# A third SBUF place for the up-projection blocks of a product-key expert layer

## The chip, the core and the metric

The kernel runs on one core of a Trainium2 chip. The metric is the device time of one execution in microseconds (us); the time of a kernel is the median of several executions. The core has a matrix engine (PE; its weight loads stand in the profile as PEld), VectorE (DVE), ScalarE (ACT), GpSimd (POOL) and SyncE (SP), and 16 DMA engines that all transfers share. Each engine runs its own instructions in order and meets the others only at semaphores.

## What is computed

One layer: a normalised input goes through two mixers (a linear recurrence and a forgetting attention), then through PEER, a product-key retrieval over 128 x 128 single-neuron experts. Only PEER matters here:

```python
def peer(h, w_q, subkeys, u_tab, v_tab):          # 1024 tokens, D = 1024
    ...                                           # top 16 of 128 keys twice, top 16 of the pairs
    def block(args):
        xb, eb, gb = args                         # tokens, their 128 experts, their gates
        pre = einsum('td,tkd->tk', xb, u_tab[eb])
        act = jax.nn.gelu(pre) * gb
        return einsum('tk,tkd->td', act, v_tab[eb])
```

`u_tab` and `v_tab` have 16384 rows of 1024 float32 values, 64 MB each.

## The kernel before

**Two ways to the same sum.** The tokens are eight tiles of 128. For five of them (640 tokens) the kernel computes `gelu(u . x)` of every expert with PE and multiplies by a gate that is zero for the experts that were not picked ("dense"). For the other three tiles the picked rows of u and v are gathered, one row for each of the 128 tokens at a time (128 x 1024 float32, 512 KB a gather), and DVE multiplies and sums them.

**The up phase** is `experts_up`. The dense part runs over 128 chunks `c` of 128 experts. For a chunk, a block of u (128 x 1024 float32, 512 KB, `peer_u_turned[c]`) is loaded into `u[c % U_RING]`; ACT rounds it to fp32r (`high`, L1763, tile `wq_then_uT_hi`); POOL (chunks up to 41 and the last four) or DVE (the others) makes the remainder (`low`, L1832 or L1930, `wq_then_uT_lo`); PE multiplies high by both halves of the tokens and low by the high half of them: 48 matmuls of 320 columns, in two halves of 24 (L1729, `expert_pre`). ACT applies gelu (L1777) and SP stores the 320 KB of activations to DRAM (L1683).

Time is counted in quarters of a chunk, `q`. In each quarter every engine also does a share of other work, by a fixed pacing: from quarter 166 on, 160 groups of gates are spread over the experts (ACT L1787 and L1795, DVE L1940, PE L1717, ACT L1770), and after every eighth group SP stores a 2 MB block of gates (L1689; the last one ACT stores at L1813). POOL issues the gathers (L1843) into seven places `rows[k % 7]`, so gather `k` waits until DVE has used row `k - 7` (L1863; L1875 for the first 48 rows of v).

**The order on SP's queue**, which issues all loads and stores of this phase but the gathers, is written out:

```python
def load(c):
    if c >= U_RING:
        wait_low(sp, c - U_RING)              # the block that lay there has been used
    sp.dma_start(u[c % U_RING], d.peer_u_turned[c]).then_inc(u_in[c % U_RING], 16)

for c in range(NK - ACT_STORES):              # 124 chunks
    if c + U_RING < NK:
        load(c + U_RING)
    sp.wait_ge(act_done, 2 * c + 2)           # both gelus of chunk c
    sp.dma_start(d.acts[c], ...)              # then the gate stores that fall in this chunk
```

Since SP waits for the gelus of chunk `c - 1` before it comes to `load(c + 2)`, that load leaves about when PE starts chunk `c`. On ACT, `high(c + 1)` stands ahead of the other work of chunk `c`, and waits there for the load; everything else of ACT in that chunk is behind it. The blocks 0 and 1 are loaded at the end of the phase before (`score`).

At the end of `experts_up` SP issues the first loads of the next phase: blocks of v (`load_v`), activations (`load_acts`) and gates (`load_gates`) of `experts_down`, mixed with the last two loads of u.

**The down phase**, `experts_down`, multiplies activations by gates, and PE multiplies the product by v (L2224); POOL gathers the remaining rows of v (L2094) and DVE adds them (L2167).

Of the kernel before, what the change touches and what calls it, by code (L numbers as in the profile page):

```python
# [13 lines left out]
P = 128  # L14
# [292 lines left out]
def recur(nc, d, m, sem):  # L307
# [13 lines left out]
    with ExitStack() as own_memory:  # L321
# [17 lines left out]
        gate_made, gate_read = sem("gate_made"), sem("gate_read")  # L339
        low_done = sem("w_lo_by_pool")  # L340
        ones_set, forget_done, decay_done = sem("ones_set"), sem("forget_done"), sem("decay_done")
        m.v_turned, m.v_kept = sem("v_turned"), sem("v_kept")
        conv_done, tanh_done, decayed = sem("conv_done"), sem("tanh_done"), sem("decayed")
        fraction_done, root_done, lru_done = sem("fraction_done"), sem("root_done"), sem("lru_done")

# [1220 lines left out]

U_RING = 2

def experts_up(nc, d, m, sem):
# [50 lines left out]
    with ExitStack() as own_memory:  # L1623
        sb = lambda n, s, t=F32: own_memory.enter_context(nc.sbuf_tensor(n, s, t))
        ps = lambda n, s: own_memory.enter_context(nc.psum_tensor(n, s, F32))
        u = [m.wq[:, 0], m.wq[:, 1]]
        uhi, ulo = m.wq_hi, m.wq_lo
        act_out = sb("expert_acts", [P, 2, DENSE])
        first_hot = sb("first_hot", [P, SLOTS, GROUP, NK])
# [16 lines left out]
        spread_ps = ps("spread_ps", [P, 2, GROUP, NK])  # L1646
        route_ps = ps("route_ps", [P, 3, P])

        u_in, uhi_done, ulo_pool, ulo_dve = m.u_in, m.uhi_done, m.ulo_pool, sem("u_lo_by_dve")
        pre_done, act_done = sem("pre_done"), sem("expert_act_done")  # L1650
        act_stored, y_of_rows_in = m.act_stored, m.y_of_rows_in
        hot_done, apart_done, gates_hot = sem("hot_done"), sem("second_apart"), sem("gates_hot")
# [18 lines left out]
        with nc.Block() as block:  # L1671
            @block.sync
            def _(sp):
                def load(c):
                    if c >= U_RING:
                        wait_low(sp, c - U_RING)
                    sp.dma_start(u[c % U_RING], d.peer_u_turned[c]).then_inc(u_in[c % U_RING], 16)

                for c in range(NK - ACT_STORES):
                    if c + U_RING < NK:  # L1680
                        load(c + U_RING)
                    sp.wait_ge(act_done, 2 * c + 2)
                    sp.dma_start(d.acts[c], act_out[:, c % 2]).then_inc(act_stored[c % 2], 16)  # L1683
                    for q in range(4 * c, 4 * c + 4):
                        for g in groups_at(q):
                            if (g + 1) % PART == 0:
                                part = g // PART
                                sp.wait_ge(spread_read, g + 1)
                                sp.dma_start(d.gates[part].rearrange("p e t -> p (e t)"),  # L1689
                                             spread[:, part % 2].rearrange("p e t -> p (e t)")  # L1690
                                             ).then_inc(spread_stored[part % 2], 16)
                    if c == 1:
                        sp.dma_start(m.y_first[:], d.x2[0:P, :]).then_inc(y_of_rows_in, 16)
                for x in range(2):
                    load(NK - ACT_STORES + U_RING + x)
                    load_v(sp, d, m, x)
                    if x:
                        sp.wait_ge(spread_stored[0], 16 * (ALL // PART // 2))
                        for y in range(2):
                            load_acts(sp, d, m, y)  # L1700
                load_gates(sp, d, m, 0, slice(0, ALL // PART - 1))
                sp.wait_ge(spread_stored[1], 16 * (ALL // PART // 2))
                load_gates(sp, d, m, 0, slice(ALL // PART - 1, ALL // PART))
                load_acts(sp, d, m, 2)
                load_v(sp, d, m, 2)
                load_acts(sp, d, m, 3)
                load_gates(sp, d, m, 1)
# [47 lines left out]
            @block.scalar  # L1755
            def _(act):
                A = nc.scalar.activation

                def high(c):
                    act.wait_ge(u_in[c % U_RING], 16 * (c // U_RING + 1))  # L1760
                    if c >= 2:
                        act.wait_ge(pre_done, 2 * c - 2)
                    A(uhi[:, c % 2], u[c % U_RING], ACT.Copy).then_inc(uhi_done, 1)  # L1763

                def spread_out(g):
                    part, col = divmod(g, PART)
                    act.wait_ge(spread_done, g + 1)
                    if col == 0 and part >= 2:
                        act.wait_ge(spread_stored[part % 2], 16 * (part // 2))
                    A(spread[:, part % 2, :, col * GROUP:(col + 1) * GROUP],  # L1770
                      spread_ps[:, g % 2].rearrange("p t e -> p e t"), ACT.Copy).then_inc(spread_read, 1)

                def gelu(c, half):
                    act.wait_ge(pre_done, 2 * c + half + 1)
                    if half == 0 and c >= 2:
                        act.wait_ge(act_stored[c % 2], 16 * (c // 2))
                    A(act_out[:, c % 2, half * WIDTH:(half + 1) * WIDTH], pre[:, (2 * c + half) % 4, 0:WIDTH],  # L1777
                      ACT.Gelu_apprx_tanh).then_inc(act_done, 1)

                def distance(g):  # L1780
                    i, first = g // GROUPS, g % GROUPS * GROUP
                    if first == 0:
                        act.wait_ge(routeT_done, 2 * i + 2)
                    if g >= SLOTS:
                        act.wait_ge(spread_done, g - SLOTS + 1)
                    for j in range(GROUP):
                        last = A(second[:, g % SLOTS, j], m.iota[:], ACT.Abs,  # L1787
                                 bias=minus[:, i % 2, 0, first + j:first + j + 1])
                    last.then_inc(apart_done, 1)

                def gate(g):
                    i, first = g // GROUPS, g % GROUPS * GROUP
                    act.wait_ge(apart_done, g + 1)
                    for j in range(GROUP):
                        last = A(second[:, g % SLOTS, j], second[:, g % SLOTS, j], ACT.Relu,  # L1795
                                 scale=minus[:, i % 2, 1, first + j:first + j + 1],
                                 bias=routeT[:, i % 2, 2, first + j:first + j + 1])
                    last.then_inc(gates_hot, 1)

                for q in range(QUARTERS):  # L1800
                    c = q // 4
                    if q % 4 == 0 and c + 1 < NK:
                        high(c + 1)
                    if q % 2 == 1:
                        gelu(c, q % 4 // 2)
                    if q % 4 == 3 and c >= NK - ACT_STORES:
                        act.wait_ge(act_done, 2 * c + 2)
                        act.dma_start(d.acts[c], act_out[:, c % 2]).then_inc(act_stored[c % 2], 16)
                    for g in groups_at(q):
                        spread_out(g)  # L1810
                        if g == ALL - 1:
                            act.wait_ge(spread_read, ALL)
                            act.dma_start(d.gates[g // PART].rearrange("p e t -> p (e t)"),  # L1813
                                          spread[:, g // PART % 2].rearrange("p e t -> p (e t)")
                                          ).then_inc(spread_stored[g // PART % 2], 16)
                    for g in hots_at(q):
                        distance(g)
                    for g in gates_at(q):
                        gate(g)
                    if q == KEYS_FROM - 2:  # L1820
                        act.wait_ge(shifted, 1)
                        A(m.pair_val[:], below_top, ACT.Exp).then_inc(exp_done, 1)
                    for f in range(F):
                        if q == min(dots_end[f] + 2, QUARTERS - 1):
                            act.wait_ge(row_used, P * (f + 1))
                            A(dots[:, f], dots[:, f], ACT.Gelu_apprx_tanh).then_inc(dots_read, 1)

            @block.gpsimd
            def _(pool):
                def low(c):  # L1830
                    pool.wait_ge(uhi_done, c + 1)
                    pool.tensor_tensor(ulo[:, c % 2], u[c % U_RING], uhi[:, c % 2].bitcast(F32), ALU.subtract  # L1832
                                       ).then_inc(ulo_pool, 1)

                def fetch(k):
# [18 lines left out]
            def _(dve):  # L1854
# [72 lines left out]

                def low(c):
                    dve.wait_ge(uhi_done, c + 1)
                    v.tensor_tensor(ulo[:, c % 2], u[c % U_RING], uhi[:, c % 2].bitcast(F32), ALU.subtract  # L1930
                                    ).then_inc(ulo_dve, 1)

                def hot_group(g):
# [311 lines left out]
def hybrid_block(nc, args, stop=None):  # L2245
# [22 lines left out]
    with ExitStack() as memory:  # L2268
        def sem(name):
            return memory.enter_context(nc.semaphore(name))  # L2270
# [19 lines left out]
        with ExitStack() as groups:  # L2290
# [45 lines left out]
            h2_rows_part = ExitStack()  # L2336
            m.h2_of_rows = sb(h2_rows_part, "h2T_of_row_tiles", [P, 2, KT, F * P], F32R, side="right")
            m.wq_in = [sem("wq_in0"), sem("wq_in1")]
            m.u_in = [sem(f"u_in{b}") for b in range(U_RING)]
            m.uhi_done, m.ulo_pool = sem("u_hi_done"), sem("u_lo_by_pool")  # L2340
            m.wq_hi_done, m.wq_lo_done = sem("wq_hi_done"), sem("wq_lo_done")
            mix_out(nc, d, m, sem)
# [95 lines left out]
```

## Time and profile before

| | |
|---|---|
| time, median of 3 executions | 2778.24 us (2774.32 to 2781.14) |
| the profiled execution: own time | 2773.48 us |
| its span, first to last instruction | 2771.7 us |
| PE / PEld busy | 97% / 86% of the span |
| DVE / ACT / POOL busy | 84% / 45% / 53% |
| DMA | 762.67 MB, mean 275 GB/s |
| up phase (first to last matmul of L1729) | 805 to 1872 us |

Lines of a profile are read so: an engine, a line of the kernel, an operation, the tile that it writes and the tiles that it reads. "Idle before" is the time that the engine stood still ahead of an instruction, and behind the arrow stands what ended it.
### The profile page before, as it was taken

The page shows a single profiled execution, that of the slowest core. Times are in us where ns is not written, and L with a number is a line of the kernel's source. Part 1 is how long each engine was busy: PE and PEld are TensorE (multiplying, and loading weights), DVE is VectorE, ACT ScalarE, POOL GpSimd, SP SyncE. Part 2 cuts the span into 40 slices and gives each one's busy share as a digit, 9 for nine tenths or more (in the row PEclk, how much of TensorE's full clock was granted, in tenths as well). Part 3 has the DMA queues.
Part 4 walks back from the last instruction along what each step waited for, and adds up shares of the span by engine and source line. Part 5 has one row for each costly group of instructions (what it writes and reads, how often), then busy time and mean ns, then how long its engine had stood idle before and what let it go on. Part 6 is the DMA issues. An engine that isn't in the chain of part 4 may idle for free. (4 is left out here: it accounts for less than half of the span.)

```text
span 2771.7 us, 40166 instructions
## 1 busy us (share of the span) xinstructions
PE 2686.2 (97%) x14987; PEld 2379.1 (86%) x14987; DVE 2326.1 (84%) x4092; ACT 1259.3 (45%) x2551; POOL 1458.9 (53%) x937
## 2 busy tenths in 40 slices
PE   7999899989999999999999999998999999999998
PEld 6777666679999999999999999997888888788887
DVE  4197797449989999888888797777999999999997
ACT  4244443223322224888898888863222222222222
POOL 1022321014248876666676666663657666666662
PEclk9999899999999999999999999999999999999999
DMA  4110101233248886999999999999999999999995
GB/s 119 46 38 23 61 1 34 81 93 101 66 152 299 301 300 228 362 395 379 391 383 397 378 386 397 388 378 369 382 390 376 391 384 391 383 391 385 388 380 219
DMA packets 332131, 762.67 MB, mean 275 GB/s; under 512 B 23248, under 2 KB 158416, under 8 KB 329376
## 3 DMA queue, kind: packets, MB, share of 16 engines
q0 software_dynamic: 111104, 403.02, 38.7%
q1 hardware_dynamic: 220112, 353.67, 35.9%
q10 hardware_dynamic: 720, 3.41, 0.3%
q8 instruction: 119, 1.95, 0.3%
q14 instruction: 76, 0.62, 0.1%
HBM read 667.73 MB, written 92.27 MB: 274 GB/s over the span
## 5 line engine op out<-in xcount | busy, mean ns | idle before, releaser
L2094 POOL DMA_INDIRECT v_rows<-in_peer_v,row_numbers x336 | 539.1, 1604 | 324.8 <-DVE y_rest L2167 176.1
L1729 PE MATMUL expert_pre<-h2T,wq_then_uT_hi 128*128 128x320 f32 x4096 | 670.9, 313 | 15.5 <-ACT wq_then_uT_hi L1763 12.8
L1843 POOL DMA_INDIRECT u_rows<-in_peer_u,row_numbers x384 | 548.3, 1428 | 247.4 <-DVE row_weights L1863 163.1
L1729 PEld LDWEIGHTS expert_pre<-h2T,wq_then_uT_hi 128*128 128x128 f32 x4096 | 610.0, 188 | 18.5 <-issue 18.4
L2224 PE MATMUL expert_out<-v_hi,w_hi 128*128 128x512 f32 x1280 | 501.0, 391 | 14.0 <-DVE w_lo L2145 14.0
L1863 DVE CUSTOM_DVE_ANT_0 u_rows<-u_rows,h_rows_kept 128x1024 f32<-128x1024 f32 x384 | 494.3, 1318 | 21.8 <-DMA u_rows<-in_peer_u,row_numbers 21.1
L2224 PE MATMUL expert_out<-v_lo,w_hi 128*128 128x512 f32 x1280 | 500.3, 391 | 0.0
L2224 PE MATMUL expert_out<-v_hi,w_lo 128*128 128x512 f32 x1280 | 499.9, 391 | 0.0
L1729 PE MATMUL expert_pre<-h2T,wq_then_uT_lo 128*128 128x320 f32 x2048 | 342.5, 309 | 0.6 <-POOL wq_then_uT_lo L1832 0.6
L2167 DVE SCALAR_TENSOR_TENSOR y_rest<-v_rows,row_weights,y_rest 128x1024 f32<-128x1024 f32 x256 | 327.2, 1283 | 17.8 <-DMA v_rows<-in_peer_v,row_numbers 17.4
L1729 PEld LDWEIGHTS expert_pre<-h2T,wq_then_uT_lo 128*128 128x128 f32 x2048 | 310.7, 188 | 1.3 <-POOL wq_then_uT_lo L1832 0.8
L2224 PEld LDWEIGHTS expert_out<-v_hi,w_hi 128*128 128x128 f32 x1280 | 241.5, 189 | 66.6 <-DVE w_lo L2145 16.3
L2224 PEld LDWEIGHTS expert_out<-v_hi,w_lo 128*128 128x128 f32 x1280 | 241.7, 189 | 50.6
L2114 ACT ACTIVATE w_hi<-pick_memory 128x640 fp32r<-128x640 f32 x128 | 94.6, 739 | 418.9 <-DVE pick_memory L2138 411.1
L2224 PEld LDWEIGHTS expert_out<-v_lo,w_hi 128*128 128x128 f32 x1280 | 241.6, 189 | 50.1
L1795 ACT ACTIVATE gated_second_hot<-gated_second_hot,routeT,minus_second_and_gate 128x128 f32<-128x128 f32 x640 | 265.9, 503 | 0.2
L2112 ACT ACTIVATE v_hi<-pick_memory 128x1024 fp32r<-128x1024 f32 x128 | 134.9, 1054 | 219.0 <-PE expert_out L2224 102.5
L1787 ACT ACTIVATE gated_second_hot<-iota,minus_second_and_gate 128x128 f32<-128x128 f32 x640 | 206.0, 409 | 0.0
L1777 ACT ACTIVATE expert_acts<-expert_pre 128x320 f32<-128x320 f32 x256 | 111.5, 436 | 202.4 <-PE expert_pre L1729 170.3
L1763 ACT ACTIVATE wq_then_uT_hi<-wq_then_u 128x1024 fp32r<-128x1024 f32 x127 | 134.9, 1062 | 120.6 <-DMA wq_then_u<-in_peer_u_turned 119.0
L1930 DVE TENSOR_TENSOR wq_then_uT_lo<-wq_then_u,wq_then_uT_hi 128x1024 fp32r<-128x1024 f32 x82 | 100.5, 1225 | 97.8 <-ACT wq_then_uT_hi L1763 91.2
L2151 DVE TENSOR_TENSOR v_lo<-pick_memory,v_hi 128x1024 fp32r<-128x1024 f32 x128 | 156.5, 1222 | 17.6 <-ACT v_hi L2112 17.6
(345 smaller groups left out, 4131.2 us busy)
## 6 DMA issues: line engine op xcount, KB each, us to landing
wq_then_u<-in_peer_u_turned SPq DMA_DIRECT2D x128, 512.0 KB
pick_memory<-in_peer_v SPq DMA_DIRECT2D x128, 512.0 KB
pick_memory<-acts_dram SPq DMA_DIRECT2D x128, 320.0 KB
acts_dram<-expert_acts SPq DMA_DIRECT2D x124, 320.0 KB
pick_memory<-gates_dram SPq DMA_DIRECT2D x31, 1280.0 KB
gates_dram<-pick_memory SPq DMA_DIRECT2D x19, 2048.0 KB
wq_then_u<-in_peer_wq SPq DMA_DIRECT2D x32, 512.0 KB, 4.0
w_in_columns<-in_w_in SPq DMA_DIRECT2D x20, 512.0 KB, 4.0
```

The costliest lines, as they stand in the source:

```text
L1729: last = nc.tensor.matmul(pre[:, (2 * c + half) % 4, 0:WIDTH], part[:, c % 2, k], m.h2T[:, t, k, HALVES[half]], start=n == 0, stop=n == le ...
L1763: A(uhi[:, c % 2], u[c % U_RING], ACT.Copy).then_inc(uhi_done, 1)
L1777: A(act_out[:, c % 2, half * WIDTH:(half + 1) * WIDTH], pre[:, (2 * c + half) % 4, 0:WIDTH], ACT.Gelu_apprx_tanh).then_inc(act_done, 1)
L1787: last = A(second[:, g % SLOTS, j], m.iota[:], ACT.Abs, bias=minus[:, i % 2, 0, first + j:first + j + 1])
L1795: last = A(second[:, g % SLOTS, j], second[:, g % SLOTS, j], ACT.Relu, scale=minus[:, i % 2, 1, first + j:first + j + 1], bias=routeT[:, i ...
L1843: pool.indirect_dma_start(rows[:, k % RING], None, table, bass.IndirectOffsetOnAxis(ap=m.row_of[:, f, slot:slot + 1], axis=0)).then_inc(fe ...
L1863: v.tensor_tensor_reduce(out=rows[:, k % RING], in0=rows[:, k % RING], in1=m.h2_kept[:, f], scale=1.0, scalar=0.0, op0=ALU.mult, op1=ALU.a ...
L2094: pool.indirect_dma_start(rows[:, k % ROW_RING], None, d.peer_v, bass.IndirectOffsetOnAxis(ap=m.row_of[:, f, slot:slot + 1], axis=0)).then ...
L2112: nc.scalar.activation(vhi[:, n % 2, c], vt[x % V_RING], ACT.Copy).then_inc(vhi_done, 1)
L2151: v.tensor_tensor(vlo[:, n % 2, c], vt[x % V_RING], vhi[:, n % 2, c].bitcast(F32), ALU.subtract).then_inc(vlo_done, 1)
L2167: v.scalar_tensor_tensor(out=m.y_of(f), in0=rows[:, k % ROW_RING], scalar=m.row_weight[:, f, slot:slot + 1], in1=m.y_of(f), op0=ALU.mult, ...
L2224: last = nc.tensor.matmul(out[:, bank], a[:, n % 2, c, tokens], e[:, n % 2, c, cols], start=opens and c == 0 and k == 0, stop=closes and c ...
```

## The change

`U_RING` becomes 3. The third place is a new SBUF tile, `third_u`, of 128 x 1024 float32; its loads are counted on a semaphore that was used in an earlier phase, from the value that it has reached. Block 2 is loaded at the start of `experts_up`, without a wait; in the loop SP then comes to `load(c + 3)` where it came to `load(c + 2)`. At the end of the phase one load of u is left (127) where there were two.

```diff
-U_RING = 2
+U_RING = 3
...
-        u = [m.wq[:, 0], m.wq[:, 1]]
+        u = [m.wq[:, 0], m.wq[:, 1], sb("third_u", [P, KT, P])]
...
-        u_in, uhi_done, ulo_pool, ulo_dve = m.u_in, m.uhi_done, m.ulo_pool, sem("u_lo_by_dve")
+        u_in = [Counted(m.u_in[0], 0), Counted(m.u_in[1], 0), Counted(m.v_turned, d.FH // 2)]
+        uhi_done, ulo_pool, ulo_dve = m.uhi_done, m.ulo_pool, sem("u_lo_by_dve")
...
                 def load(c):
                     if c >= U_RING:
                         wait_low(sp, c - U_RING)
-                    sp.dma_start(u[c % U_RING], d.peer_u_turned[c]).then_inc(u_in[c % U_RING], 16)
-
+                    sp.dma_start(u[c % U_RING][:], d.peer_u_turned[c]).then_inc(u_in[c % U_RING].semaphore, 16)
+
+                load(2)
                 for c in range(NK - ACT_STORES):
                     if c + U_RING < NK:
                         load(c + U_RING)
...
                 for x in range(2):
-                    load(NK - ACT_STORES + U_RING + x)
+                    if NK - ACT_STORES + U_RING + x < NK:
+                        load(NK - ACT_STORES + U_RING + x)
                     load_v(sp, d, m, x)
...
                 def high(c):
-                    act.wait_ge(u_in[c % U_RING], 16 * (c // U_RING + 1))
+                    u_in[c % U_RING].wait(act, 16 * (c // U_RING + 1))
...
-            m.u_in = [sem(f"u_in{b}") for b in range(U_RING)]
+            m.u_in = [sem("u_in0"), sem("u_in1")]
```

The rest of the diff writes `[:]` behind `u[c % U_RING]` in `high` and both `low`, and renames the semaphore.

## Rows read from the trace of the kernel before

**Rows 1.** The page: busy time, share of the span and instructions by engine

```profile
PE 2686.2 (97%) x14987; PEld 2379.1 (86%) x14987; DVE 2326.1 (84%) x4092; ACT 1259.3 (45%) x2551; POOL 1458.9 (53%) x937
```

**Rows 2.** Stretches: length, busy time (instructions) of each engine, clock, DMA share, GB/s

```profile
805.00:1100.00 295.00, 293.54 (x2001) 293.30 (x2002) 287.90 (x987) 84.75 (x135) 232.42 (x134) 1.00 0.82 282
1100.00:1850.00 750.00, 737.51 (x5300) 733.88 (x5300) 634.98 (x915) 646.46 (x1688) 489.61 (x339) 1.00 1.00 385
1850.00:1882.00 32.00, 22.60 (x145) 21.59 (x144) 17.74 (x13) 8.01 (x14) 10.49 (x6) 0.90 1.04 371
2000.00:2771.00 771.00, 760.15 (x3342) 627.63 (x3340) 728.27 (x763) 196.31 (x236) 474.13 (x298) 0.99 1.01 371
```

**Rows 3.** Waits, 1100 to 1850 us: who for whom, us in total, times, longest

```profile
POOL u_rows L1843 <- DVE row_weights L1863: 169.1, 102, 7.7
ACT wq_then_uT_hi L1763 <- DMA wq_then_u<-in_peer_u_turned: 96.3, 21, 7.0
DVE wq_then_uT_lo L1930 <- ACT wq_then_uT_hi L1763: 91.2, 47, 6.6
...
DVE u_rows L1863 <- DMA u_rows<-in_peer_u,row_numbers: 16.4, 12, 3.4
...
PE expert_pre L1729 <- ACT wq_then_uT_hi L1763: 11.5, 8, 2.5
...
PE expert_pre L1729 <- POOL wq_then_uT_lo L1832: 0.6, 1, 0.6
```

**Rows 4.** Waits, 1850 to 1882 us

```profile
DVE y_first L1875 <- DMA u_rows<-in_peer_v,row_numbers: 10.3, 5, 4.2
...
PE expert_out L2224 <- DVE w_lo L2145: 8.1, 1, 8.1
...
PEld expert_pre L1729 <- issue: 1.5, 1, 1.5
PE expert_pre L1729 <- ACT wq_then_uT_hi L1763: 1.3, 1, 1.3
```

**Rows 5.** Timeline, one late load: start, us, engine and line, idle before in brackets

```profile
1254.40 0.55 SPq L1689 DMA_DIRECT2D gates_dram<-pick_memory  x1
1254.99 0.49 SPq L1677 DMA_DIRECT2D wq_then_u<-in_peer_u_turned  x1
...
1263.00 0.87 SPq L1677 DMA_DIRECT2D wq_then_u<-in_peer_u_turned  x1
...
1265.89 1.23 DVE L1863 CUSTOM_DVE_ANT_0 u_rows<-u_rows,h_rows_kept 128x1024 f32<-128x1024 f32 x1 [2.38 <-DMA u_rows<-in_peer_u,row_numbers]
...
1271.10 1.06 ACT L1763 ACTIVATE wq_then_uT_hi<-wq_then_u 128x1024 fp32r<-128x1024 f32 x1 [6.46 <-DMA wq_then_u<-in_peer_u_turned]
...
1272.30 2.58 PE L1729 MATMUL expert_pre<-h2T,wq_then_uT_hi 128*128 128x320 f32 x16 [2.23 <-ACT wq_then_uT_hi L1763]
```

**Rows 6.** SP's own waits, 1100 to 1850 us

```profile
SPq L1683 <- ACT expert_acts L1777: 577.2, 74, 13.7
SPq L1677 <- DVE wq_then_uT_lo L1930: 0.6, 1, 0.6
```

**Rows 7.** Line 1763 from 1100 to 1850 us: count, duration, first and last start

```profile
L1763 ACT ACTIVATE wq_then_uT_hi<-wq_then_u x83: 1047/1061/1110, 1105.2 to 1845.6; 128x1024 fp32r<-128x1024 f32 x83
```

**Rows 8.** Shorter stretches of the up phase, columns as in Rows 2

```profile
1530.00:1540.00 10.00, 7.53 (x43) 7.30 (x42) 6.66 (x12) 7.75 (x21) 2.31 (x2) 0.83 0.96 373
...
1175.00:1250.00 75.00, 75.00 (x546) 75.00 (x545) 63.20 (x101) 64.92 (x169) 49.96 (x36) 1.00 1.00 389
...
1325.00:1400.00 75.00, 72.88 (x525) 72.26 (x524) 64.97 (x102) 63.28 (x166) 49.27 (x36) 1.00 1.00 393
```

**Rows 9.** Timeline of SP at the end of the up phase

```profile
1852.83 1.16 SPq L1996 DMA_DIRECT2D pick_memory<-acts_dram  x2
1854.03 18.89 SPq L1981 DMA_DIRECT2D pick_memory<-gates_dram  x2
1872.96 0.43 SPq L1996 DMA_DIRECT2D pick_memory<-acts_dram  x1
```

More of the change, by code:

```diff
@@ L341, in recur @@
         ones_set, forget_done, decay_done = sem("ones_set"), sem("forget_done"), sem("decay_done")
-        m.v_turned, m.v_kept = sem("v_turned"), sem("v_kept")
+        m.v_turned, m.v_kept = sem("v_turned_then_u_in2"), sem("v_kept")
         conv_done, tanh_done, decayed = sem("conv_done"), sem("tanh_done"), sem("decayed")
@@ L1759, in high @@
                 def high(c):
-                    act.wait_ge(u_in[c % U_RING], 16 * (c // U_RING + 1))
+                    u_in[c % U_RING].wait(act, 16 * (c // U_RING + 1))
                     if c >= 2:
                         act.wait_ge(pre_done, 2 * c - 2)
-                    A(uhi[:, c % 2], u[c % U_RING], ACT.Copy).then_inc(uhi_done, 1)
+                    A(uhi[:, c % 2], u[c % U_RING][:], ACT.Copy).then_inc(uhi_done, 1)
                 def spread_out(g):
@@ L1831, in low @@
                     pool.wait_ge(uhi_done, c + 1)
-                    pool.tensor_tensor(ulo[:, c % 2], u[c % U_RING], uhi[:, c % 2].bitcast(F32), ALU.subtract
+                    pool.tensor_tensor(ulo[:, c % 2], u[c % U_RING][:], uhi[:, c % 2].bitcast(F32), ALU.subtract
                                        ).then_inc(ulo_pool, 1)
@@ L1929, in low @@
                     dve.wait_ge(uhi_done, c + 1)
-                    v.tensor_tensor(ulo[:, c % 2], u[c % U_RING], uhi[:, c % 2].bitcast(F32), ALU.subtract
+                    v.tensor_tensor(ulo[:, c % 2], u[c % U_RING][:], uhi[:, c % 2].bitcast(F32), ALU.subtract
                                     ).then_inc(ulo_dve, 1)
```

## Prediction

> **What bounds the kernel now.** I began with the page. PE is busy for 97% of the span [rows 1], so what can still be won is what PE loses, and the change touches one phase only. I therefore asked for a table of stretches: the up phase in two parts, its end, and the down phase [rows 2]. Until 1100 us PE loses 295 - 293.54 = 1.5 us with the DMA engines at 0.82. From 1100 to 1850 us, when the gates are spread as well, PE loses 750 - 737.51 = 12.5 us, its weight loads show 750 - 733.88 = 16.1 us of holes, and the DMA share is 1.00 at 385 GB/s. The down phase (PE 760 of 771 us) has none of the changed loads.
>
> Then the waits of that stretch [rows 3]. The reader is to see a chain: ACT stands 96.3 us in all before `high`, waiting for a block of u; DVE stands 91.2 us before `low` because `high` is late; PE itself stands only 11.5 us, in 8 places, because ACT had room to be late. In the next stretch PE waits once more, 1.3 us [rows 4]. Nearly all of PE's 12.5 us is thus the late loads: the other wait that carries a name of this phase is 0.6 us for POOL's `low`.
>
> A timeline shows how a load comes late [rows 5]. SP stores 2 MB of gates at 1254.4 us and issues a block of u behind it at 1255.0. ACT gets it at 1271.1, 16.1 us after the issue, having stood 6.5 us; PE then stands 2.2 us. DVE has meanwhile waited 2.4 us for a gathered row, so the gathers suffer from the same burst.
>
> Last, SP's own waits [rows 6]: 577.2 us for the gelus of a chunk and 0.6 us for a place of u. Read alone, this says that places are not short. But the load that SP reaches after the gelus of chunk c - 1 is, by the order written out, the one for chunk c + `U_RING`. A third place turns that from c + 2 into c + 3, and this is what makes the load sooner.
>
> **The change part by part.** *The pitch.* ACT's `high` starts 83 times from 1105.2 to 1845.6 us [rows 7]: 740.4 / 82 = 9.03 us a chunk. Each load of u is issued that much sooner against its use.
>
> *What goes.* ACT's longest wait for a load is 7.0 us [rows 3], under 9.03, so with unchanged time to landing all of ACT's 96.3 us goes, and with it DVE's 91.2 us and PE's waits. PE gains at least 11.5 + 1.3 = 12.8 us [rows 3, 4]. By the weight loads, which have no tail that covers a hole, the holes are 16.1 us plus 1.5 in the next stretch [rows 2, 4], 17.6 us. PE's clock also falls with the holes: in the 10 us around 1535 us PE stood 2.5 us and the granted clock was 0.83 [rows 8], a mean of its two levels, 1.2 and 2.4 GHz, so 0.17 x 10 = 1.7 us of full clock went. Upper bound: 17.6 + 1.7 = 19.3 us. As a check, PE does 546 matmuls in 75 us where it loses nothing [rows 8]; its 5300 would then take 728 us and not 750, 22 us less; the mix of narrow and wide matmuls makes this rougher.
>
> *What stays the same.* SP issues the same transfers in the same order, only each u block is the next one. ACT, DVE, POOL and PE run the same instructions; the semaphore taken over is waited on like the old one. The block loaded at the start falls where DMA is at 0.82 and PE loses 1.5 us in 295 [rows 2]: nothing, and 0.52 MB / 282 GB/s = 1.9 us at most if it stood in PE's way.
>
> *What moves at the end.* With one load of u left there, SP no longer waits for `low` of chunk 125 before the second block of v, two blocks of activations and most of the first gates, which it issues from 1852.8 us [rows 9]. They can leave a chunk sooner. That gains nothing: SP then stands at the store of the last gates in any case (18.9 us, until 1873) [rows 9]. It can cost: they carry 0.52 + 2 x 0.33 + 1.2 = 2.4 MB, 2.4 / 385 = 6.2 us of all the DMA engines, and DVE already waits 10.3 us there for its last rows [rows 4]. As SP ends the phase at about the same time as DVE, and the bytes before that end are the same in either order, I take 0; 6.2 is the other end. The 8.1 us in which PE waits for the first products of the down phase [rows 4] stays.
>
> *What the freed time asks of DMA.* 385 GB/s x 750 us = 289 MB, 3.48 MB a chunk. At 728 us for the stretch that must be 397 GB/s. The rows show 389 GB/s over 75 us with PE at full pace, and 393 GB/s over another 75 us [rows 8]. At 393 the stretch takes 289 / 0.393 = 735 us, 15 less; at 389 it takes 742, 8 less. Both were reached with ACT and DVE still stopping and so holding gathers back, so neither is a proven ceiling; I take the higher, 15 us.
>
> *What is late next.* The gathers. POOL holds back for a used place 169.1 us [rows 3], so a DVE that doesn't stop asks for rows sooner, and the bursts of gates are still there. DVE waits 16.4 us in 12 places for rows now. It is busy 635 of 750 us, 7.65 us of a chunk; at full pace (728 / 83 = 8.77) it has 1.1 us of room a chunk, some 4.9 us between two of the 19 stores of gates. A few row waits will pass through to PE: I take 2 us off.
>
> **The sum.** 15 - 2 = 13 us. The profiled execution took 2773.5 us (span 2771.7 and 1.8 around it) and would take 2760.5. It lies 4.8 us under the median of 2778.2; measured against the median the forecast is 2778.2 - 13 = 2765 us. Its own range goes from 2758 (19.3 and rounding) to 2769.9, beyond which the gain is under 0.3% (8.3 us). That is about what a measurement of this kernel can tell from no change.
>
> **The rivals.**
>
> *The wait moves to the gathered rows.* The DMA share is 1.00, and blocks that come sooner take turns that gathers had. If 389 GB/s is what DMA can hold with this mix, the gain is 8 us less the 2 for rows: 2772 us. For it: the share, and the row waits in [rows 5]. Against it: PE lost nothing in the stretch at 389, and the down phase runs at a share of 1.04 just after the change of phase [rows 2], so 1.00 isn't the end of the scale.
>
> *DMA has nothing left.* If 385 GB/s is the ceiling, 289 MB take 750 us in any order, and every microsecond that ACT stops waiting DVE waits for rows: 2778 us. The Trainium skill ("DMA: Bandwidth & Descriptors", Specifications) puts HBM's limit for one core at about 358 GB/s. By that rule DMA would be over its limit already and the gain 0; the trace has 385 GB/s over 750 us [rows 2], so the measurement speaks against it. The skill's page "HBM Reference" (Specifications) gives about 425 GB/s for a core that streams alone; an estimate from that page is 289 / 0.425 = 680 us, by which DMA would not bind here. No row shows that rate.
>
> *Slower: `low` and the spread come late.* Today ACT's stop during a burst also stops SP, which waits for the gelus. With the change SP goes on and puts another store of activations and another block of u, 0.33 + 0.52 MB, into each burst: 0.85 MB / 385 GB/s = 2.2 us that the gathers, and DVE behind them, come later. DVE's `low`, which PE needs in the middle of the chunk, stands in line behind the row. If all of it reached PE at each of 19 stores it would cost 42 us, less the 17 won: 2778 + 25 = 2803 us. It decides once DVE falls back more per burst than the 4.9 us that it can make up. Now it is 16.4 / 12 = 1.4 us a wait, so 1.4 + 2.2 = 3.6: under the point, but not far. The Trainium skill (the same DMA page, "Queues, rings and completion order") says that a DMA engine goes round the queues that have work, packet by packet; this trace names no packet's turn, and by the rule SP's earlier loads would slow gathers and not wait behind them.
>
> *The loads don't come sooner.* If the store of gates ahead of a load on SP's queue sets its landing and not its issue, the block is late still. It speaks against it that the shifted block has a whole pitch of 9.03 us in hand and the longest wait is 7.0: 2778 us only if landings also grow by more than 2 us.
>
> **Chances.** Forecast 0.59; wait moves to rows 0.25; DMA full 0.05; loads not sooner 0.03; slower 0.08. Faster by over 0.3%: 0.59. Within 0.3%: 0.25 + 0.05 + 0.03 = 0.33. Slower: 0.08. The range for 8 in 10 reaches from 2757 us (19.3 us gained, and a microsecond or two for the spread of the executions) to 2779 us, which takes in the cases without gain and leaves out the slower one and some of the tails.
>
> **What would show each step.** ACT's waits for `wq_then_u` from 1100 us on fall from 96 us to a few; DVE's waits for `high` change into waits for PE's pace or for rows. PE's waits for `high` are gone, and the granted clock has no dip before the end of the up phase. DMA goes from 385 to about 393 GB/s in that stretch, and `high` comes every 8.85 us. The down phase keeps its length. I am wrong if DVE's waits for rows grow by as much as ACT's shrink and PE's waits now name `wq_then_uT_lo` or `first_hot` (the rows, or the slower case), if the phase ends no sooner though PE's waits are gone (the end's extra loads), or if ACT still waits for blocks.

## The result and the profile after

The changed kernel took 2750.50 us (median of 6 runs, 2748.08 to 2752.79) where the kernel before took 2775.24 us (median of 6, 2771.29 to 2781.14): a ratio of 0.9916 with an interval of 0.9905 to 0.9927, 24.7 us less. That is outside the range of 2757 to 2779 us, on its fast side. The profiled execution took 2751.19 us, its span is 2749.4 us, 22.3 less than before.

In the page, the line of PE answers to [rows 1]. The group under it is that of PE's matmuls with `high`: busy and mean ns, then idle time before them. The only idle time left there is 2.3 us, at the start of the phase.

```profile
PE 2680.8 (98%) x14987; PEld 2375.2 (86%) x14987; DVE 2325.4 (85%) x4092; ACT 1271.9 (46%) x2551; POOL 1439.9 (52%) x937
...
L1732 PE MATMUL expert_pre<-h2T,wq_then_uT_hi 128*128 128x320 f32 x4096 | 669.3, 312 | 2.3 <-PEq L1411 2.3
```

The table of stretches of the changed kernel, columns as in [rows 2], with a short stretch below:

```profile
805.00:1100.00 295.00, 292.55 (x1994) 292.31 (x1995) 283.55 (x987) 82.39 (x134) 228.33 (x134) 1.00 0.82 283
1100.00:1850.00 750.00, 750.00 (x5424) 749.99 (x5423) 651.31 (x922) 665.00 (x1695) 482.63 (x344) 1.00 1.01 396
1850.00:1882.00 32.00, 27.62 (x124) 23.05 (x123) 20.67 (x25) 14.19 (x18) 7.24 (x5) 0.95 1.04 376
2000.00:2749.00 749.00, 737.83 (x3242) 607.12 (x3240) 706.03 (x739) 192.37 (x231) 461.88 (x288) 1.00 1.00 370
1350.00:1400.00 50.00, 50.00 (x365) 50.00 (x364) 41.30 (x66) 45.14 (x117) 29.66 (x25) 1.00 1.02 410
```

Between 1100 and 1850 us PE has no hole any more: 750.00 of 750 us, and 5424 matmuls in place of 5300. The weight loads, the stricter witness, show 749.99. DMA carries 396 GB/s in place of 385 at nearly the same share (1.01), and 410 GB/s in one 50 us stretch.

The waits of that stretch answer to [rows 3] (who for whom, us in total, times, longest):

```profile
POOL u_rows L1846 <- DVE row_weights L1866: 172.9, 131, 4.3
DVE wq_then_uT_lo L1933 <- ACT wq_then_uT_hi L1766: 69.2, 50, 3.1
...
ACT pick_memory L1773 <- PE spread_ps L1720: 58.7, 93, 1.9
...
ACT expert_acts L1780 <- PE expert_pre L1732: 21.3, 46, 3.1
DVE u_rows L1866 <- DMA u_rows<-in_peer_u,row_numbers: 17.2, 26, 1.3
DVE y_first L1878 <- DMA u_rows<-in_peer_v,row_numbers: 10.1, 9, 2.8
```

ACT's 96.3 us of waits for blocks of u are gone without a remainder. So are PE's waits for `high`. DVE's waits for `high` are 69.2 us still, none over 3.1 us: ACT itself now waits for PE (58.7 us for the spread gates and 21.3 for the gelus) and reaches `high` at PE's pace. DVE's waits for rows are 17.2 + 10.1 = 27.3 us. Before they were 16.4 in this stretch and 10.3 behind it, 26.7 in all [rows 3, 4]; they have hardly changed, but the phase now ends sooner, so that the last of them fall ahead of 1850 us. None came through to PE.

The same burst of gates as in [rows 5], now in the timeline of the changed kernel (start, us, engine and line):

```profile
1254.26 0.43 SPq L1691 DMA_DIRECT2D gates_dram<-pick_memory  x1
1254.73 0.52 SPq L1678 DMA_DIRECT2D third_u<-in_peer_u_turned  x1
...
1273.11 1.05 ACT L1766 ACTIVATE wq_then_uT_hi<-third_u 128x1024 fp32r<-128x1024 f32 x1
```

The block behind the store of gates goes into the third place, and ACT begins its `high` 18.4 us after the issue without having stood, where it stood 6.46 us of 16.1 before. Line 1766 answers to [rows 7]; its two rows together (two places and the third) make 85 times:

```profile
L1766 ACT ACTIVATE wq_then_uT_hi<-wq_then_u x57: 1040/1047/1060, 1105.6 to 1840.7; 128x1024 fp32r<-128x1024 f32 x57
L1766 ACT ACTIVATE wq_then_uT_hi<-third_u x28: 1041/1046/1053, 1114.5 to 1825.7; 128x1024 fp32r<-128x1024 f32 x28
```

The pitch is (1840.7 - 1105.6) / 84 = 8.75 us where it was 9.03.

The end of the phase, in the timelines. First the kernel before: SP's load of the last part of the first gates, DVE's last row of the phase, ACT's last store, SP's last load, DVE's first work of the next phase, and the first matmul of it:

```profile
1864.09 8.83 SPq L1981 DMA_DIRECT2D pick_memory<-gates_dram  x1
...
1872.71 1.28 DVE L1875 SCALAR_TENSOR_TENSOR y_first<-u_rows,row_weights,y_first 128x1024 f32<-128x1024 f32 x1 [1.11 <-DMA u_rows<-in_peer_v,row_numbers]
...
1873.05 0.33 ACTq L1808 DMA_DIRECT2D acts_dram<-expert_acts  x1
...
1874.42 0.45 SPq L1981 DMA_DIRECT2D pick_memory<-gates_dram  x1
...
1877.61 0.82 DVE L2138 TENSOR_TENSOR pick_memory<-pick_memory 128x640 f32<-128x640 f32 x1 [3.62 <-PEq L1671]
...
1880.63 0.79 PE L2224 MATMUL expert_out<-v_hi,w_hi 128*128 128x512 f32 x1 [8.08 <-DVE w_lo L2145]
```

The changed kernel, the same six in order of time (the first one by itself):

```profile
1846.56 2.68 SPq L1984 DMA_DIRECT2D pick_memory<-gates_dram  x1
...
1849.20 1.28 DVE L1878 SCALAR_TENSOR_TENSOR y_first<-u_rows,row_weights,y_first 128x1024 f32<-128x1024 f32 x1 [0.70 <-DMA u_rows<-in_peer_v,row_numbers]
...
1850.71 0.44 SPq L1984 DMA_DIRECT2D pick_memory<-gates_dram  x1
...
1854.08 0.33 ACTq L1811 DMA_DIRECT2D acts_dram<-expert_acts  x1
...
1854.94 0.83 DVE L2141 TENSOR_TENSOR pick_memory<-pick_memory 128x640 f32<-128x640 f32 x1 [4.46 <-PEq L1672]
...
1857.96 0.50 PE L2227 MATMUL expert_out<-v_hi,w_hi 128*128 128x512 f32 x1 [4.38 <-DVE w_lo L2148]
```

Before, DVE ended its last row at 1873.99 us, 0.6 us after ACT's last store, and began the next phase 3.62 us behind that row. SP's last load left at 1874.42, after one issue that took 8.83 us by itself. In the changed kernel DVE is through with its rows 3.6 us ahead of ACT's last store, SP's issue takes 2.68 us, and the next phase begins on DVE 0.5 us behind the store. PE's wait fell from 8.1 us [rows 4] to 4.4. DVE and SP were both late before; which of the two PE waited for is settled below, from all runs.

Where the 22.3 us of the span came from: the up phase runs from 805.1 to 1872.2 us before (start of its first and last matmul) and from 805.7 to 1853.3 us after, 1067.1 against 1047.6, so -19.5. From there to the first matmul of the down phase it is 8.4 before and 4.7 after, -3.7. The phase begins 0.6 later, and the down phase is 0.4 longer. Together -22.2.

### The profile page after: what moved, and what is told of

It reads as the page before. It is cut to its first block and busy times, and to the rows that moved or that the text cites. A ratio compares the mean times of both kernels' runs of the same rounds, so it can differ in the third digit from the quotient of the medians.

```text
span 2749.4 us, 40166 instructions
## 1 busy us (share of the span) xinstructions
PE 2680.8 (98%) x14987; PEld 2375.2 (86%) x14987; DVE 2325.4 (85%) x4092; ACT 1271.9 (46%) x2551; POOL 1439.9 (52%) x937
## 5 line engine op out<-in xcount | busy, mean ns | idle before, releaser
L1846 POOL DMA_INDIRECT u_rows<-in_peer_u,row_numbers x384 | 530.6, 1382 | 245.5 <-DVE row_weights L1866 168.1
L1866 DVE CUSTOM_DVE_ANT_0 u_rows<-u_rows,h_rows_kept 128x1024 f32<-128x1024 f32 x384 | 489.9, 1302 | 27.4 <-DMA u_rows<-in_peer_u,row_numbers 26.7
L2154 DVE TENSOR_TENSOR v_lo<-pick_memory,v_hi 128x1024 fp32r<-128x1024 f32 x128 | 156.4, 1222 | 17.4 <-ACT v_hi L2115 17.4
L1720 PE MATMUL spread_ps<-gated_second_hot,first_hot 128*128 128x128 f32 x1280 | 168.3, 274 | 0.0
L108 PE MATMUL product<-hT_hi_lo,w_in_hi 128*128 128x512 f32 x640 | 157.6, 399 | 3.4 <-DVE hT_hi_lo L237 2.4
```

What stands on the lines that cost most here:

```text
L108: last = nc.tensor.matmul(to, w[:, i % 2, k], m.hh[:, part, k, cols], start=n == 0, stop=n == len(terms) - 1)
L1720: last = nc.tensor.matmul(spread_ps[:, g % 2, j], first_hot[:, g % SLOTS, j], second[:, g % SLOTS, j], start=True, stop=True)
L1846: pool.indirect_dma_start(rows[:, k % RING], None, table, bass.IndirectOffsetOnAxis(ap=m.row_of[:, f, slot:slot + 1], axis=0)).then_inc(fe ...
L1866: v.tensor_tensor_reduce(out=rows[:, k % RING], in0=rows[:, k % RING], in1=m.h2_kept[:, f], scale=1.0, scalar=0.0, op0=ALU.mult, op1=ALU.a ...
L2154: v.tensor_tensor(vlo[:, n % 2, c], vt[x % V_RING], vhi[:, n % 2, c].bitcast(F32), ALU.subtract).then_inc(vlo_done, 1)
```

## The experiments

Two questions were open. Why did the phase give all of its holes back, and is it the place, the earlier issue, or the burst that a load stands behind? And why did the end of the phase gain 3.7 us where I had forecast none?

**e1_end_held** is the changed kernel with SP held at the end of the phase as the second place had held it before:

```diff
                 for x in range(2):
                     if NK - ACT_STORES + U_RING + x < NK:
                         load(NK - ACT_STORES + U_RING + x)
+                    if x:
+                        wait_low(sp, NK - 3)
                     load_v(sp, d, m, x)
```

> The changed kernel, but SP waits again for low of chunk 125 before the second block of v, so that the first loads of the down phase leave a chunk later, as before the change. Theory A (the end is won because SP reaches its last wait and the loads behind it sooner): the up phase keeps its 19.8 us, the gap of PE between the phases goes from 4.7 back to about 8.4 us, and of the 24.7 us of the change about 21 are left. Rival B (the gap shrinks only because the up phase ends without a late block of u): the gap stays at 4.7 us and the time is that of the changed kernel.

It took 2749.45 us, ratio 0.9917 (0.9903 to 0.9932). PE's wait at the end, among the waits from 1835 us on, is unchanged:

```profile
PE expert_out L2229 <- DVE w_lo L2150: 4.4, 1, 4.4
```

That is rival B: the loads that can leave a chunk sooner are not what shortened the end.

**e8_end_late** holds SP there for the first gelu of the same chunk:

```diff
+                    if x:
+                        sp.wait_ge(act_done, 2 * (NK - 3) + 1)
                     load_v(sp, d, m, x)
```

> The changed kernel, but SP waits until half of chunk 125 is done before the second block of v, so that this block, two blocks of activations and the first gates leave about 4 us later against PE's end than in the run that held them for low of chunk 125 (there 23.1 us ahead of it, in the kernel before 20.2). Theory A (the gap is set by when SP gets its last small gate loads out, and these queue behind what it issued late): the gap goes from 4.7 to 8 us or more, the time is 3 to 7 us above the changed kernel's. Rival B (the gap shrank only because no block of u is late in the last chunk): the gap stays at 4.7 to 5 us and the time is the changed kernel's.

2751.35 us, 0.9924 (0.9908 to 0.9941). SP now issues the first gates at 1837.24 us, 10.5 us later than in the changed kernel (1826.74). Behind them it stands 4.0 us for the store of the last gates, where it stood 19.3, and is through at the same time. Its timeline (the two loads of gates with that wait in one row):

```profile
1837.24 9.43 SPq L1986 DMA_DIRECT2D pick_memory<-gates_dram  x2
...
1848.36 0.43 SPq L1986 DMA_DIRECT2D pick_memory<-gates_dram  x1
```

The wait at the end is 4.4 us again. Both holds together leave theory A of the end (the sooner SP's loads, the shorter the wait) without support.

**e2_end_alone** is the kernel before with two places, in which only the end is moved: the first loads of the down phase leave ahead of the last block of u.

```diff
+                load(NK - 2)
                 for x in range(2):
-                    load(NK - ACT_STORES + U_RING + x)
                     load_v(sp, d, m, x)
...
                 load_gates(sp, d, m, 0, slice(0, ALL // PART - 1))
+                load(NK - 1)
```

> The kernel before, with two places, but the blocks of v, activations and gates at the end are issued ahead of the last load of u. Theory A: the up phase is unchanged but for its last chunk, whose block lies behind 2.4 MB and may come up to 6 us later; the gap between the phases shrinks by 3 to 4 us; together between 4 us faster and 3 us slower. Rival B: the gap stays at 8.4 us and the time is unchanged or up to 6 us slower.

2788.14 us, 1.0049 (1.0034 to 1.0064): slower by 14 us, beyond what I had expected of either theory. Its waits from 1835 to 1900 us, SP's issue of the last block of u, the matmuls ahead of and behind PE's long wait, and two short stretches there in the table:

```profile
ACT wq_then_uT_hi L1763 <- DMA wq_then_u<-in_peer_u_turned: 17.2, 1, 17.2
PE expert_pre L1729 <- ACT wq_then_uT_hi L1763: 11.7, 1, 11.7
...
PE expert_out L2224 <- DVE w_lo L2145: 5.4, 1, 5.4
```

```profile
1854.35 17.85 SPq L1677 DMA_DIRECT2D wq_then_u<-in_peer_u_turned  x1
...
1863.15 2.51 PE L1729 MATMUL expert_pre<-h2T,wq_then_uT_hi 128*128 128x320 f32 x16
...
1878.52 4.60 PE L1729 MATMUL expert_pre<-h2T,wq_then_uT_hi 128*128 128x320 f32 x16 [11.69 <-ACT wq_then_uT_hi L1763]
```

```profile
1863.00:1866.00 3.00, 3.00 (x23) 3.00 (x22) 0.33 (x1) 0.00 (x0) 0.00 (x0) 1.00 0.98 410
1878.50:1883.00 4.50, 4.48 (x17) 4.50 (x18) 0.00 (x0) 0.53 (x2) 2.32 (x1) 0.50 1.16 311
```

One late block costs PE 11.7 us in place of 1.3 [rows 4], 10.4 more. What made it late is its issue: behind the load of gates SP stood 17.85 us in it. After PE's wait the granted clock is 0.50, the lower of its two levels, and the sixteen matmuls that took 2.51 us ahead of the wait take 4.60, so 2.1 more. PE's wait at the end falls by 2.7 us. Together 10.4 + 2.1 - 2.7 = 9.8 us of the 14.6 by which the span is longer. The rest lies in pieces of 1 to 2 us ahead of the phase, in it ahead of that wait, and in the down phase; none of these was looked into. I had left both the issue and the clock out.

**e3_order** has two places and moves only the load in the order written out: each block is asked for one chunk sooner, ahead of a chunk's stores that it stood behind before. A block still follows each burst, but one that is used a chunk later.

```diff
+                load(U_RING)
                 for c in range(NK - ACT_STORES):
-                    if c + U_RING < NK:
-                        load(c + U_RING)
+                    load(c + U_RING + 1)
                     sp.wait_ge(act_done, 2 * c + 2)
...
-                    load(NK - ACT_STORES + U_RING + x)
+                    if x:
+                        load(NK - 1)
```

> Two places, as before, but SP comes to each load of u ahead of the wait for the gelus of the chunk before and waits only for the place: some 5 us sooner, and ahead of the stores. The end of the phase is that of before. Theory A (what counts is when the load is issued against its use): ACT's waits for blocks fall from 96 us to 20 or less, PE's holes go, 14 to 20 us faster. Rival B (a place in reserve is needed, or DMA has no more to give): ACT still waits over 60 us, and the gain is under 6 us.

2750.45 us, 0.9915 (0.9901 to 0.9928), the time of the changed kernel. The stretch from 1100 us, then a timeline of SP:

```profile
1100.00:1850.00 750.00, 750.00 (x5424) 749.99 (x5423) 646.82 (x918) 662.19 (x1687) 485.60 (x343) 1.00 1.01 395
```

```profile
1250.64 0.32 SPq L1683 DMA_DIRECT2D acts_dram<-expert_acts  x1
1251.00 0.43 SPq L1689 DMA_DIRECT2D gates_dram<-pick_memory  x1
1254.39 0.33 SPq L1677 DMA_DIRECT2D wq_then_u<-in_peer_u_turned  x1
```

The load waits 3.0 us for its place (`low` of the block before it) and still leaves early enough: its `high` starts at 1269.87 us, 15.5 us behind the issue, and ACT doesn't wait for blocks at all. The third place spares SP that wait, and the time gains nothing by it.

**e4_split** has two places and the old order; each store of gates of 2 MB is cut into four of 32 partitions, one per chunk:

```diff
+                pieces = []
                 for c in range(NK - ACT_STORES):
...
-                                sp.dma_start(d.gates[part].rearrange("p e t -> p (e t)"),
...
+                                pieces += [(g // PART, slice(o, o + 32)) for o in range(0, P, 32)]
+                    for part, some in pieces[:1] if c < NK - ACT_STORES - 1 else pieces:
+                        sp.dma_start(d.gates[part, some].rearrange("p e t -> p (e t)"),
+                                     spread[some, part % 2].rearrange("p e t -> p (e t)")
+                                     ).then_inc(spread_stored[part % 2], 16)
+                    del pieces[:1]
```

> Two places, as before, but each 2 MB store of gates is cut into four of 32 partitions, one after the activations of each of four chunks. Theory A (the loads are late because they queue behind the burst on SP's queue): ACT's waits fall below 40 us and the kernel is 10 to 19 us faster. Rival B (they are late because the DMA engines are full on average): the same bytes give the same waits, about 96 us, and the time stays within 5 us of before.

2751.42 us, 0.9920 (0.9908 to 0.9933). The stretch from 1100 us:

```profile
1100.00:1850.00 750.00, 750.00 (x5424) 749.91 (x5422) 643.96 (x918) 662.48 (x1687) 484.42 (x342) 1.00 1.01 395
```

and its waits, there and at the end of the phase:

```profile
ACT wq_then_uT_hi L1766 <- DMA wq_then_u<-in_peer_u_turned: 19.7, 25, 2.2
...
PE expert_out L2227 <- DVE w_lo L2148: 7.1, 1, 7.1
```

This is theory A: without bursts two places and the late issue do. ACT waits 19.7 us, at most 2.2 at a time, and nothing reaches PE. The wait at the end stays long, 7.1 us.

**e5_four** adds a fourth place to the changed kernel:

```diff
-U_RING = 3
+U_RING = 4
-        u = [m.wq[:, 0], m.wq[:, 1], sb("third_u", [P, KT, P])]
+        u = [m.wq[:, 0], m.wq[:, 1], sb("third_u", [P, KT, P]), sb("fourth_u", [P, KT, P])]
...
                 load(2)
+                load(3)
```

> Four places, each load two chunks sooner than before. Theory A (with three places no block is late any more, so there is nothing left to win): up phase and time as in the changed kernel, within 3 us. Rival B (blocks that come sooner take turns from the gathered rows): DVE's waits for rows grow and PE begins to wait for low or first_hot, some microseconds slower than the changed kernel.

2749.03 us, 0.9911 (0.9896 to 0.9927): no difference from three places that these intervals show. PE was full already.

**e6_half_more** and **e7_more** are the changed kernel in which every second block, or every block, of activations is stored a second time, to spare memory: 0.33 MB more for each. Besides, only the counts that wait for these stores are changed. The edit for every second block (in e7_more the condition is `if True`):

```diff
                     sp.dma_start(d.acts[c], act_out[:, c % 2]).then_inc(act_stored[c % 2], 16)
+                    if c % 2 == 0:
+                        sp.dma_start(d.spare[c], act_out[:, c % 2]).then_inc(act_stored[c % 2], 16)
```

> The changed kernel, and every second block of activations is stored a second time to a spare place in DRAM: 0.16 MB more a chunk, 3.64 MB, which at PE's full pace of 8.75 us needs 416 GB/s in place of 396. Theory A (the DMA engines had room above 396 GB/s): PE loses under 10 us in the stretch from 1100 us on. Rival B (396 is about the ceiling): 3.64 MB / 396 GB/s = 9.2 us a chunk, some 37 us slower than the changed kernel.

> The changed kernel, and every block of activations is stored a second time: 0.33 MB more a chunk, 3.81 MB, 435 GB/s at PE's full pace. It should pass the ceiling in either case: the GB/s of the stretch from 1100 us on is then what the DMA engines give with this mix. Theory A: 405 to 415 GB/s, about 9.3 us a chunk, 45 us slower than the changed kernel. Rival B: 396 GB/s, 9.6 us a chunk, 70 us slower.

e6_half_more took 2757.77 us, 0.9945 (0.9927 to 0.9963); e7_more 2797.76 us, 1.0078 (1.0055 to 1.0101). The stretch from 1100 us and waits of e6_half_more:

```profile
1100.00:1850.00 750.00, 745.64 (x5383) 743.93 (x5383) 647.06 (x917) 663.90 (x1692) 496.24 (x344) 1.00 1.02 411
```

```profile
DVE u_rows L1870 <- DMA u_rows<-in_peer_u,row_numbers: 65.1, 65, 4.9
...
DVE y_first L1882 <- DMA u_rows<-in_peer_v,row_numbers: 16.4, 18, 3.2
...
PE expert_pre L1734 <- POOL wq_then_uT_lo L1839: 4.1, 3, 2.3
```

and of e7_more:

```profile
1100.00:1850.00 750.00, 727.25 (x5197) 720.80 (x5196) 626.14 (x902) 654.45 (x1668) 457.88 (x329) 1.00 1.02 412
```

```profile
DVE u_rows L1870 <- DMA u_rows<-in_peer_u,row_numbers: 100.3, 110, 3.7
...
PE expert_pre L1734 <- DVE wq_then_uT_lo L1937: 22.6, 18, 3.1
DVE y_first L1882 <- DMA u_rows<-in_peer_v,row_numbers: 16.1, 16, 3.6
```

Twice the extra stores raise the rate from 411 to 412 GB/s only, and PE pays: here is the ceiling of this mix of transfers. The changed kernel at 396 lies 4% under it, so theory A holds in both runs. Neither run has a wait of ACT for u, and what gives way is what the rivals had named, the rows, DVE's `low` behind them, and PE.

**The end of the phase over all runs.** Against the start of PE's last matmul of the phase: when DVE's last row ends; when DVE's next work, the first of the down phase, begins; how long SP's issue of the last part of the first gates takes; when SP's last load of the phase follows; and PE's wait behind it. All in us, from the timelines; e2_end_alone is left to the end.

| kernel | DVE's last row ends | DVE's next work | SP's long issue takes | SP's last load | PE's wait |
|---|---|---|---|---|---|
| e8_end_late | -4.7 | +1.7 | 3.84 | -2.4 | 4.4 |
| e5_four | -3.7 | +1.7 | 2.17 | -3.6 | 4.4 |
| the changed kernel | -2.8 | +1.7 | 2.68 | -2.6 | 4.4 |
| e1_end_held | -2.8 | +1.7 | 2.25 | -2.8 | 4.4 |
| e3_order | -1.9 | +2.2 | 2.47 | -1.1 | 4.7 |
| e6_half_more | -0.3 | +3.3 | 4.89 | +0.5 | 6.1 |
| e4_split | +0.8 | +4.4 | 6.65 | +2.1 | 7.1 |
| the kernel before | +1.8 | +5.4 | 8.83 | +2.2 | 8.1 |
| e7_more | +3.8 | +7.4 | 6.75 | +3.5 | 10.1 |

PE's wait follows DVE's last row. In the lower four DVE begins its next work 3.6 us behind that row in each, and from e6_half_more to e7_more the row and the wait both move by 4.1 us. SP's column does not fit so: e4_split and the kernel before have SP's last load at the same place and a wait that differs by 1.0 us, as DVE's rows do. In the upper four DVE has long been done; the phase ends with ACT's last store, at the same place in all, and 4.4 us is what is left. e3_order lies between: its DVE then waited for the gates to land. So the end gained 3.7 us because DVE's last row came 4.5 us sooner against PE. In the timelines POOL issued its last gather of the phase 17.0 us ahead of PE's last matmul before and 19.6 after, and DVE used it 17.4 and 15.5 us later. What makes these rows late is not separated: the extra stores do (e6_half_more, e7_more against the changed kernel), but for e4_split and the kernel before no run tells. What the 3.6 us are spent on isn't shown either. In e2_end_alone SP and DVE were through 13 us before PE, which waited for u, and PE's wait of 5.4 us at the end is not explained.

## Why the prediction was wrong

The direction and the mechanism were right. The late blocks behind the stores of gates were the whole of what PE lost, and one chunk sooner was enough, as the pitch against the longest wait (9.03 against 7.0) had said. What I had named as signs came: ACT's 96.3 us to nothing, no `high` among PE's waits, no dip of the clock, the down phase as long as it was. The first estimate, an upper bound of 19.3 us, is what the phase gave: 19.5. Two later steps took it down and one left the end of the phase out, and each was wrong. By size:

- **"What the freed time asks of DMA": 15 us, measured 19.5.** I worked out that the stretch would need 397 GB/s, and took the best rate seen over 75 us, 393, as the limit, though I had noted that ACT's and DVE's stops held it down. The changed kernel carries 396, and e6_half_more and e7_more show 411 and 412. The rates in [rows 8] were what the stopped engines asked for, not what DMA could give. A share of 1.00 beside 385 GB/s told nothing of the room: at 412 it reads 1.02, and the 1.04 that I cited against that rival stood beside 371 [rows 2].
- **"The 8.1 us in which PE waits for the first products of the down phase stays": 0, measured 3.7.** The reasoning was that SP ends the phase at about the same time as DVE, with the same bytes ahead of that end in either order. It is so that moving SP's loads of the end does nothing (e1_end_held, e8_end_late). But the wait hung on DVE's last row, and I took DVE's end as fixed: against PE's last matmul it came 4.5 us sooner, from 1.8 us behind to 2.8 ahead. I had the lines, DVE's 10.3 us of waits for its last rows [rows 4], and used them only as a possible cost. I had also read the 18.9 us of SP in [rows 9] as one wait for the last store of gates. It was a wait of 9.5 us and an issue of 8.83. The 6.2 us that I kept as the other end of that cost did not appear in the changed kernel, nor in e1_end_held or e8_end_late.
- **"What is late next": 2 us for rows, measured 0.** The waits for rows from 1100 us to the end of the phase hardly changed, 26.7 to 27.3 us. Spread over the 19 stores of gates that is 1.4 us each, under the 4.9 us that I had worked out as DVE's room, so by my own point none should have been taken off. The runs with extra stores are roughly in line with the point: e6_half_more has (65.1 + 16.4) / 19 = 4.3 us and PE loses 4.4 us in all, e7_more has 6.1 us and PE loses 22.8. Their waits, 83 and 126 in number, are no longer tied to those 19 stores, so this doesn't test it closely.

In sum 13 + 4.5 + 3.7 + 2 = 23.2, less the 1.0 us by which the phase began later and the next took longer, makes the 22.2 measured. The range failed with them: its lower end was the 19.3 us with a microsecond or two, and the end of the phase lay outside the sum altogether. Another 3.0 us lie between the median of 2778.24 that I measured against and the 2775.24 of six runs.

The rivals. The wait did not move to the rows, and `low` and the spread did not come late. Longer waits for rows, and PE waiting for `low` behind them, do appear with the extra stores, at 411 and 412 GB/s. That DMA had nothing left is refuted by 396 GB/s with PE at its pace. The Trainium skill ("DMA: Bandwidth & Descriptors", Specifications) gives about 358 GB/s for a core's HBM; these runs stand against it, with 396 GB/s over 750 us. The Trainium skill's page "HBM Reference" (Specifications) has about 425 GB/s for a core that streams alone. That figure is nearer: the most that a run here held over 750 us is 412. That the loads would not come sooner is refuted by ACT's waits for blocks, which went from 96.3 us to none.

What I had not asked is whether a place was needed. SP's wait of 0.6 us for places [rows 6] had told that it was not: e3_order gains as much with two, by the order alone, and e4_split by taking the burst away.

## What to carry to other kernels

Where a hand-written queue order puts a load behind a large store, ask first how long before its use the load is issued and what stands ahead of it in its queue: moving the issue or cutting the store gained here what a further buffer gained. A rate of DMA measured while its consumers stop is a demand, and a limit only when extra transfers no longer raise it; what an engine loses to late loads is the better estimate of what comes back. Look at the seam to the next phase as well, since a lag of an engine that PE doesn't wait for within a phase, DVE and its rows here, is paid there.

## What the runs showed of the hardware

The busy share of the DMA engines hardly moves near the top: 1.00 at 385 GB/s, 1.01 at 396, 1.02 at 410 to 412. An issue can itself hold up the engine that makes it: SP's issue of one and the same load of gates took from 2.17 us (e5_four) to 8.83 (the kernel before), and that of a block of u 17.85 in e2_end_alone, where others took some 0.4. Each of these stood behind the load of 1.2 MB of gates on the same queue. In the nine runs whose profile gives that load's landing, all but the kernel before, the issue ended 1.3 to 4.1 us ahead of it. These issues did not set PE's wait at the end of the phase.

After a single hole of 11.7 us in PE's work (e2_end_alone) the granted clock was 0.50, and sixteen matmuls took 4.60 us in place of 2.51.
